# The end of the program: one engine waits instead of five

## The diff under test

`barrier` now gets the names of the output's semaphores. It appends waits to SyncE's list alone: first the transfers, other than the output's, whose last signal no engine has waited for, then the last step of each of the other four engines, then the output's four semaphores. The other four lists end with their last step.

```diff
-    def barrier(self):
-        targets = [("p_" + e, self.prog[e]) for e in ENGS if self.prog[e] > 0]
-        targets += [("d_" + s, c) for s, c in self.dma_cnt.items()]
+    def barrier(self, outs):
+
+        met = {}
         for e in ENGS:
-            w = self.waited[e]
-            waits = []
-            for sk, val in targets:
-                if sk == "p_" + e:
-                    continue
-                if w.get(sk, 0) < val:
-                    w[sk] = val
-                    waits.append((sk, val))
-            if waits:
-                self.q[e].append((waits, None, None))
+            for sk, val in self.waited[e].items():
+                met[sk] = max(met.get(sk, 0), val)
+        waits = [("d_" + s, c) for s, c in self.dma_cnt.items() if s not in outs and met.get("d_" + s, 0) < c]
+        waits += [("p_" + e, self.prog[e]) for e in ENGS if self.prog[e] > 0 and e != "sp"]
+        waits += [("d_" + s, self.dma_cnt[s]) for s in outs]
+        self.q["sp"].append((waits, None, None))
...
         N.emit(S, HOW)
-        S.barrier()
+        S.barrier([f"yo{s}" for s in range(4)])
         S.emit(nc, st)
```

## The program it belongs to

```python
h = rmsnorm(x, norm_mix_g[l]) * (1.0 + sc1) + sh1
x_rnn, y_rnn, u_pool, g_a, g_b = jnp.split(h @ w_in[l], ...)
branch_a = (jax.nn.gelu(y_rnn) * rg_lru(causal_conv(x_rnn, ...), ...)) @ w_branch_a[l]
branch_b = multiscale_pool(u_pool, ...) @ w_branch_b[l]
merged = jax.nn.sigmoid(g_a) * branch_a + jax.nn.sigmoid(g_b) * branch_b
x = x + gt1 * (merged @ w_out[l])
h = rmsnorm(x, norm_mlp_g[l]) * (1.0 + sc2) + sh2
ff = jnp.square(jax.nn.relu(h @ w_up[l]))
x = x + gt2 * (ff @ w_down[l])
return rmsnorm(x, final_g)
```

## Where the time went without the edit

| what | before |
|---|---|
| time, median of 3 runs | 1195.91 us (1193.9 to 1196.95) |
| profiled execution: time | 1194.25 us |
| profiled execution: span of the slowest core (core 3) | 1192.7 us |
| spans of the eight cores | 1187.3 to 1192.7 us |
| TensorE matmul, busy | 1066.4 us (89%) |
| VectorE, ScalarE, GpSimd busy | 716.0, 685.6, 244.4 us |
| instructions on the core | 17083 |

### Its profile

One profiled execution on the slowest core, in us unless ns is written; L12 is line 12 of the kernel. 1 busy time (PEld: TensorE's weight loads), 2 busy tenths in 40 slices (PEclk: granted clock), 3 DMA queues, 4 the chain that ended last, 5 costly groups with the idle time before them and its releaser, 6 DMA issues.

```text
span 1192.7 us, 17083 instructions; the slowest of 8 cores (1187.3 to 1192.7 us)
## 1 busy us (share of the span) xinstructions
PE 1066.4 (89%) x5262; PEld 495.2 (42%) x5262; DVE 716.0 (60%) x1060; ACT 685.6 (57%) x1054; POOL 244.4 (20%) x307
## 2 busy tenths in 40 slices
PE   0356698999999899899799999999999999999994
PEld 0123344444444344344344444444444444444441
DVE  4557988853666969778786685037311647162444
ACT  2267899566879687648787047830355130545463
POOL 2413353112404134112221022000000000030145
PEclk9988798999999999999899999999999999999997
DMA  9999777763256494424226413604032140010013
GB/s 277 224 199 195 187 186 182 208 177 106 45 150 126 70 226 84 115 40 129 45 98 208 172 72 74 104 1 71 15 57 35 37 68 5 1 53 19 19 71 124
DMA packets 46233, 127.37 MB, mean 107 GB/s; under 512 B 3888, under 2 KB 11456, under 8 KB 43840
## 3 DMA queue, kind: packets, MB, share of 16 engines
q1 hardware_dynamic: 21920, 90.82, 23.3%
q0 software_dynamic: 24224, 35.46, 21.8%
HBM read 144.93 MB, written 29.37 MB: 146 GB/s over the span
## 4 chain that ended last, share of the span: by engine, by line
PE 77%; DMA 7%; issue 4%; DVE 4%; ACT 3%; SPq 2%; POOL 1%; DVEq 0%; ACTq 0%; POOLq 0%
PE ps L583 75%; DMA w_x<-w_in 3%; DMA xt<-xin 2%; DMA ada<-w_adaT 2%; SPq L551 2%; DVE xr L565 1%; ACT a L557 1%; PE ps L663 1%; DVE a L565 1%; PE ps L916 1%; POOL stat L572 1%; ACT poolB L557 0%; PE ps L1098 0%; DVE xrb L565 0%; DVE xn L565 0%
## 5 line engine op out<-in xcount | busy, mean ns | idle before, releaser
L565 DVE TENSOR_TENSOR ps<-ps,gtb 128x512 f32<-128x512 f32 x160 | 111.7, 699 | 253.2 <-PE ps L583 253.1
L583 PE MATMUL ps<-h2T,wup 128*128 128x512 bf16 x1024 | 223.5, 379 | 0.2 <-ACT h2T L557 0.2
L583 PE MATMUL ps<-wdn,ff 128*128 128x512 bf16 x1024 | 222.6, 379 | 0.0
L557 ACT ACTIVATE ps<-ps 128x512 f32<-128x512 f32 x128 | 74.1, 584 | 183.3 <-PE ps L583 182.6
L565 DVE SCALAR_TENSOR_TENSOR xr<-ps,vecs,xr 128x510 f32<-128x510 f32 (+2 forms) x192 | 135.4, 740 | 58.1 <-ACT xr L557 54.9
L583 PEld LDWEIGHTS ps<-wdn,ff 128*128 128x128 bf16 x1024 | 100.3, 98 | 120.7 <-issue 0.2
L583 PEld LDWEIGHTS ps<-h2T,wup 128*128 128x128 bf16 x1024 | 99.8, 98 | 119.9 <-issue 0.3
L565 DVE TENSOR_TENSOR x<-ps,x 128x512 f32<-128x512 f32 x160 | 110.3, 691 | 15.8 <-DVE ps L565 1.2
L572 POOL TENSOR_TENSOR thi<-thi,a 128x1024 f32<-128x1024 f32 x32 | 79.0, 2476 | 177.7 <-ACT a L557 101.7
L565 DVE TENSOR_TENSOR_SCAN a<-thr,hst,thi 128x512 f32<-128x512 f32 x64 | 85.8, 1376 | 17.3 <-POOL thi L572 17.2
L572 POOL TENSOR_SCALAR stat<-stat 128x1 f32<-128x1 f32 x65 | 18.2, 280 | 344.0 <-ACT xn L557 192.6
(11 more groups left out here) (125 smaller groups left out, 1437.4 us busy)
## 6 DMA issues: line engine op xcount, KB each, us to landing
wTb<-w_adaT SPq DMA_DIRECT2D x32, 512.0 KB, 5.6
xt<-xin SPq DMA_DIRECT2D x29, 512.0 KB, 8.3
ada<-w_adaT SPq DMA_DIRECT2D x16, 512.0 KB, 18.5
x<-xin SPq DMA_DIRECT2D x16, 512.0 KB, 10.6
yout<-x SPq DMA_DIRECT2D x16, 512.0 KB, 2.7
wdn<-w_dn POOLq DMA_DIRECT2D x6, 1024.0 KB, 15.1
wup<-w_up POOLq DMA_DIRECT2D x6, 1024.0 KB, 15.8
q_h<-hTm SPq DMA_DIRECT2D x4, 1024.0 KB, 7.3
```

The costliest lines, as they stand in the source:

```text
L557: N.add("act", lambda e: e.activation(out=out() if callable(out) else out, in_=in_() if callable(in_) else in_, func=func, **kw), reads=re ...
L565: return m(**args)
L583: ins = e.matmul(ps[tok.bank][:, lo:hi], lhsT=l, rhs=r, start=(first and i == 0), stop=(last and i == n - 1))
```

## A guess before measuring

TensorE's slow waits plus 3.2 us were taken as the bound. SyncE's earlier finish would save 3.7 us and TensorE's pace 0 to 2 us more, summed to about -4.3 us: 1191.6 us, range 1189.4 to 1193.4 us.

## On the chip

About level: a run takes 0.47% less time than it did.

| what | before | after |
|---|---|---|
| time, median | 1194.91 us (8 runs) | 1189.2 us (8 runs) |
| ratio after to before | | 0.9953, 95% interval 0.9941 to 0.9966 |
| profiled execution: time | 1194.25 us | 1189.46 us |
| profiled execution: span of the slowest core | 1192.7 us (core 3) | 1187.9 us (core 1) |
| instructions on that core | 17083 | 16767 |

The kernel became faster by 0.47%, some 5.6 us of 1194.91. One of the eight executions of each kernel fell into a slower state of the chip (1350.54 and 1339.23 us); it is counted in the medians, and the ratio leaves it out. The last line of the table is the change seen by itself. For each core it is the span less the end of the last scaling on VectorE, so it leaves out how early or late a core got there. Its middle falls from 10.1 to 4.34 us, by 5.76 us, and within each execution the eight cores agree to 0.1 us.

The account below looks back on a forecast made before the run.

Parts of the forecast that it names:

- TensorE is thus the last, and the span ends 1192.7 - 1189.5 = 3.2 us after its last wait.: End of the kernel before: TensorE's 65 waits last until 1189.5 us, later than the other engines' waits; span ends 3.2 us later.
- the 3.2 us: Stretch from TensorE's last wait at 1189.5 us to the span's end at 1192.7 us, assumed to stay behind SyncE.
- The sum: Span end near 1189.0 us, 3.7 us less, and another 0 to 2 us: about -4.3 us in all, 1191.6 us.
- SyncE's end at 1185.4 to 1186.0 us: After the change SyncE keeps some ten waits, most passed while the last store is in flight, and is through then.
- if part of those 3.2 us is TensorE's own slow pace: Closing stretch: TensorE could spend that part earlier, so another 0 to 2 us would go.
- The place of the last arithmetic: VectorE's scaling of the last output tile ends at 1182.59 us, leaving about 10 us of span behind it.
- the lengths of the lists: Barrier waits per engine at the end of the kernel before: SyncE 59, GpSimd 66, ScalarE 81, TensorE 65.
- TensorE's slow pace: TensorE's barrier waits follow each other at 6.9 us / 64 = 0.11 us, against about 0.06 us on SyncE.
- the store: Last output tile's store, issued by SyncE at 1182.67 us, lands 2.7 us later, near 1185.4 us; no bound.
- The rival, a closing that grows because SyncE comes last: Closing steps formerly overlapped start after SyncE; tail grows from 3.2 to 8 us, about 1197 us; slower by over 0.3%: 0.03.

## Looking back

### Why the prediction was wrong

The forecast was 1191.6 us, 4.3 us less than the 1195.91 us given for before, with a range of 1189.4 to 1193.4 us. Measured were 1189.2 us against 1194.91 us in the same comparison: faster as forecast, and by more than 0.3%, which it held likeliest (0.63), but below the range by 0.2 us. Of the 2.4 us between forecast and measurement, about 1.0 us is the level of the kernel before, which lay that much lower over eight runs than over the three; the rest is the gain, 5.6 us by the ratio where 4.3 were forecast. From the level given, that gain would have led to 1190.3 us, inside the range; that would have been luck, because the mechanism was wrong.

**The main cause of the gain.** Where the block of the five lists closes, the trace has one DRAIN instruction on each engine and then signals by which the engines meet. GpSimd's DRAIN took 5.55 us with nothing left to do on GpSimd, where the others, when idle, took 7 to 53 ns. Before the change it could begin only when GpSimd had walked through 66 waits, 4.3 us behind VectorE's last operation, and the span ended 4.3 + 5.55 + 0.2 = 10.1 us behind that operation. After it, GpSimd has no list, and its DRAIN ends 5.6 us behind its own last operation. That operation is over 0.18 + 1.28 = 1.46 us ahead of VectorE's end, so with 0.2 us for the signals the span ends 5.6 - 1.46 + 0.2 = 4.34 us behind VectorE. With GpSimd's list alone put back into the changed kernel, all 10.1 us were there again and the kernel took as long as before (ratio 0.9999, 0.9987 to 1.0012). With a single wait put there in its place, for VectorE's last step, the end came 5.87 us behind VectorE.

**The step that failed: "TensorE is thus the last, and the span ends 1192.7 - 1189.5 = 3.2 us after its last wait."** The engine whose list ended last was taken for the one that sets the end, and the 3.2 us behind it for TensorE's own or everybody's closing. They were the remainder of GpSimd's DRAIN, which had begun at 1186.9 us, when GpSimd's shorter list was through, and ended at 1192.45. TensorE's list was the second bound: put back alone into the changed kernel, it made the end 7.3 us behind VectorE, with 0.4 us behind the start of its last wait. Taking GpSimd's list alone from the kernel before gave 7.3 us as well.

**The sum.** It took the lists' end from 1189.5 us to SyncE's end at 1185.4 to 1186.0 us, kept the 3.2 us, and allowed 0 to 2 us more "if part of those 3.2 us is TensorE's own slow pace". Added up with the middle of that allowance the terms give 4.7 us less, not the 4.3 us that stand there. In the measured kernel 1.6 us lie behind SyncE's last wait in their place, and they too are GpSimd's. The measured gain at the end has neither term: it is 10.1 - 4.34 = 5.76 us, the walk of GpSimd's list (4.3 us) and the 1.5 us by which its work ends ahead of VectorE's. That the forecast gain came within 1.5 us of it is luck.

**What held.** The place of the last arithmetic, the lengths of the lists, TensorE's slow pace (6.9 us again when its list was put back), and the store: SyncE's last wait came 2.7 us behind VectorE, where 2.8 to 3.4 were forecast, and the store didn't bound the end. Nothing ahead of the end was seen to change: matmul stayed at 1063 to 1066 us busy and VectorE at 716.0. The rival, a closing that grows because SyncE comes last, did not occur: SyncE's own DRAIN took 7 ns.

**How it could have been read.** The rows were in the trace of before, under a line that isn't one of computing or waiting: the `with` statement around the program. The views of busy time leave a DRAIN out, and the chain of waits ended with VectorE's last operation, 10 us ahead of the end of the span. The Trainium skill, "Perfetto Trace Analysis", section "Sequencer-only Instruction (DRAIN, etc)", says that such an instruction's record begins when its semaphores are satisfied and so leaves its waiting out. The trace agrees for the waits: each is listed with 17, 21 or 51 ns, however long it held its engine. By that reading the 5.55 us are GpSimd's own and not a wait for another engine, which fits with their being the same behind an idle GpSimd (5549 ns) as behind one that one wait had held (5545 ns).

### What to carry to other kernels

Where a span goes on behind the last arithmetic, list every instruction there, engine by engine, DRAINs and signals too, and find the one with which the final signals begin; the engine with the longest list of waits needn't be it. Where GpSimd's last DRAIN is as long as here, put no wait at the end of its list that it doesn't need, not even one, if it would hold GpSimd past its own last work, and let one engine that closes fast, here SyncE, wait for everything. In this kernel 4.34 us behind VectorE remain, of which SyncE needs about 2.8 us for the store and the signals 0.2 us; an estimate from these rows is that up to 1.3 us more would come free if GpSimd's last work ended earlier. That was not tried, and this work yields the statistic that VectorE's last scaling waits for, so another engine would have to do it.

### What the runs showed of the hardware that was not expected

GpSimd's DRAIN at the close took 5545 to 5549 ns with nothing outstanding on the engine, and 7083 to 7114 ns when it began beside a last operation of 1.5 us; on SyncE, ScalarE, VectorE and TensorE, when idle, it took 7 to 53 ns. Beside work still under way those took about as long as the work: VectorE's 1297 to 1301 ns beside an operation of 1.28 us, TensorE's 4075 ns on all eight cores after the change, from 1173.2 to 1177.3 us on core 1, where the last matmuls ran until 1177.2 us. The 5.55 us are no fixed price of a DRAIN on GpSimd: the program also opens with one DRAIN on each engine, and GpSimd's there took 167 to 169 ns on every core of all six kernels, beside four short MEMSETs. From the trace of before:

```profile
L462 POOLq DRAIN  x1: 168/168/168, 0.6 to 0.6; - x1
```

Between the two GpSimd has computed and has issued transfers; which of it makes the last DRAIN long stays open, because no run changed it.

A wait of the long lists cost 6.9 us / 64 = 108 ns on TensorE and 4.3 us / 65 = 66 ns on GpSimd, where one pause of about 0.35 us is counted in.
